# A two-layer decoder step on one core: compress units reordered around a layer norm, embedding tiles moved ahead of closing sums, attention pairs merged

## What was changed

In layer 0 the order of the compress units changes: the key and value units of the last three samples are regrouped, the mean moves behind unit 11, `stats` of the layer norm behind unit 14, and `spread` between the two halves of unit 15; the output of unit 15 is computed within the first pass of `pw2`. The stores of the convolution's state move behind the loads of the fourth page block. In both layers the embedding's first tile comes ahead of `stats` and its second ahead of `spread`, and the input of the gate is split chunk by chunk. The third weight block of the first MLP stage is split directly after the norm's root. In the attention the loads of the prompt's key and value rows get semaphores of their own and are issued apart, window keys are loaded one place earlier, and the two branches of a pair are merged for the first two query tiles (48 pairs in place of 64).

```diff
-            BLOCKS += [("win_k", _b)] + [("sel_pages", _b + 1)] * (_b + 1 < NB) + [("win_v", _b)]
+            BLOCKS += [(_s2, _b + 1) for _s2 in ("win_k", "sel_pages") if _b + 1 < NB] + [("win_v", _b)]
...
-UNITS = [(b, v) for b in range(NB - 2) for v in range(2)] + [(b, v) for v in range(2) for b in (NB - 2, NB - 1)]
+UNITS = [(b, v) for b in range(NB - 3) for v in range(2)] + [(b, v) for v in range(2) for b in range(NB - 3, NB)]
+UNIT_BANK = [(2, 0, 1, 3)[u % 4] for u in range(2 * NB)]
+UNIT_BANK[2 * NB - 3], UNIT_BANK[2 * NB - 1] = 3, 0
+OUT_BANK = [4 + u % 2 for u in range(2 * NB - 1)] + [1]
+LAST_K = UNITS.index((NB - 1, 0)) + 1
...
-PAIRS = [(c, r, n) for c in range(C) for n in range(PT) for r in range(2)]
-PER_C = 2 * PT
+PAIRS = [(c, rs, n) for c in range(C) for rs, n in [((0, 1), 0), ((0, 1), 1), ((0,), 2), ((1,), 2), ((0,), 3), ((1,), 3)]]
+PER_C = len(PAIRS) // C
...
+            def pair_rows(v):
+
+                sp.wait_ge(w_ready, W_OF["v_tok"] + v + 1)
+                for e in range(2):
+                    for later in range(2):
+                        sp.dma_start(kv_pairs[64 * later:64 * later + 64, 1 - v, e:e + 3:2, 0:SEQ - later],
+                                     kv_cmp[64 * e:64 * e + 64, 2 * v:2 * v + 2, later:SEQ]).then_inc(pairs_in[v], 16)
...
                 if (src, row) == ("w1", 0):
-                    sp.wait_ge(w_ready, W_OF["out"])
                     sp.wait_ge(act_freed, FREED[FIRST["kv_cmp"] + 3][1])
...
+                    pair_rows(0)
...
-                if (src, row) == ("cmp_pages", 1):
+                if (src, row) == ("cmp_pages", 3):
                     sp.wait_ge(glu_done, 2 * C)
                     sp.dma_start(out["conv_p"], conv_in[:, :, SEQ:EXT_P]).then_inc(conv_stored, 16)
...
                 if (src, row) == ("w1", 0):
+                    pair_rows(1)
                     sp.wait_ge(rot_done, 12)
                     sp.wait_ge(cmp_stored, 16 * 2)
-                    sp.dma_start(k_cmp_s, k_kept.rearrange("p b (g c) -> p b g c", g=2)).then_inc(cmp_in, 16)
-                    sp.dma_start(v_cmp_s, v_kept).then_inc(cmp_in, 16)
+                    sp.dma_start(k_cmp_s, k_kept.rearrange("p b (g c) -> p b g c", g=2)).then_inc(cmp_in[0], 16)
+                    sp.dma_start(v_cmp_s, v_kept).then_inc(cmp_in[1], 16)
...
                 for m in range(C):
                     if m == 1:
+                        stats(norm)
+                    elif m == 2:
                         spread(norm)
                     t = FIRST[f"ple{layer}"] + m
...
                 for half in range(2):
+                    if half == 1 and u == 2 * NB - 1:
+                        compress_out(u - 1)
+                        spread(1)
                     for j in range(8):
...
-            for u in range(2 * NB - 2):
+            for u in range(2 * NB):
                 if u < 2:
                     c_column(u)
                 compress(u)
-                if u >= 1:
+                if 1 <= u < 2 * NB - 1:
                     compress_out(u - 1)
...
-            for u in (2 * NB - 2, 2 * NB - 1):
-                compress(u)
-                compress_out(u - 1)
-            compress_out(2 * NB - 1)
-            stats(1)
-            spread(1)
-            dense("pw2")
+                if u == 2 * NB - 5:
+                    mean()
+                if u == 2 * NB - 2:
+                    stats(1)
+            pe.wait_ge(hid_ready, 2 * NB - 1)
+            pe.wait_ge(w2_out, 2 * NB - 1)
+            dense("pw2", beside=lambda: compress_out(2 * NB - 1))
             stats(2)
             spread(2)
             mlp(0)
-            stats(4)
             ple(0, 4)
...
-            pe.wait_ge(cmp_in, 16 * 2)
+            pe.wait_ge(cmp_in[0], 16)
...
             for v in range(2):
+                pe.wait_ge(pairs_in[v], 16 * 4)
...
+                for at, r in enumerate(rs):
+                    for e in range(2):
+                        part = slice(64 * e, 64 * e + 64)
+                        last = nc.tensor.matmul(ps[:, 2 * (i % 2) + e, at * (n + 1) * P:(at + 1) * (n + 1) * P],
+                                                q_rot[part, c, n * P:(n + 1) * P],
+                                                k_rot[part, 2 * r + c // 4, 0:(n + 1) * P], start=True, stop=True)
...
                 std(n)
+                split_weight(W_OF[f"up{layer}0"] + 2)
...
-            def ple(layer):
+            def ple(layer, update):
...
+                out_of(0)
+                out_of(1)
                 for m in range(C):
-                    p = tile(f"ple{layer}", m)
-                    nc.scalar.activation(halves(emb[:, m, :]), p, ACT.Copy).then_inc(act_freed, 1)
+                    hi_part(f"x{layer}", m, x[:, m, :], (x_ready, C * update + m + 1))
+                    if m + 2 < count:
+                        out_of(m + 2)
...
-                    if name is not None:
+                    if name.startswith("x"):
+                        lo_part(name, m, x[:, m, :])
+                    else:
                         hi, lo = split_input(name)
...
-            for m in range(C + 2):
-                if m < C:
-                    nc.vector.tensor_tensor(halves(y[:, m, :]), halves(y[:, m, :]), STAT, ALU.subtract).then_inc(centred, 1)
-                if m >= 2:
-                    add_square(1, m - 2)
+            for m in range(C):
+                nc.vector.tensor_tensor(halves(y[:, m, :]), halves(y[:, m, :]), STAT, ALU.subtract).then_inc(centred, 1)
+            for m in range(C):
+                add_square(1, m)
```

More of the change, by code:

```diff
@@ L177, with columns_of @@
 EARLY, LATE = list(range(C - 1)), [C - 1]
-PAIRS = [(c, r, n) for c in range(C) for n in range(PT) for r in range(2)]
-PER_C = 2 * PT
+PAIRS = [(c, rs, n) for c in range(C) for rs, n in [((0, 1), 0), ((0, 1), 1), ((0,), 2), ((1,), 2), ((0,), 3), ((1,), 3)]]
+PER_C = len(PAIRS) // C
+SCALED = [0]
+for _c, _rs, _n in PAIRS:
+    SCALED.append(SCALED[-1] + 2 * len(_rs))
+def columns_of(i):
+    _, rs, n = PAIRS[i]
+    return len(rs) * (n + 1) * P
 T_GROUPS = []
@@ L273, in program @@
         w1 = at_byte("w1", [P, 2, 16, P], ring_byte + 4 * BLK)
+        assert [PLACE[B_OF["w", W_OF["v_tok"] + v]][0] for v in range(2)] == [WB, 0]
         kv_pairs = at_byte("kv_pairs", [P, 2, KV, SEQ], ring_byte)
@@ L299, in program @@
         least = kvc_flat[:, 2128:2144]
-        nmax_p = kvc_flat[:, 2144:2152]
-        sum_p = kvc_flat[:, 2152:2160]
-        rec_p = kvc_flat[:, 2160:2168]
+        nmax_p = kvc_flat[:, 2144:2160]
+        sum_p = kvc_flat[:, 2160:2176]
+        rec_p = kvc_flat[:, 2176:2192]
         k_cmp_p = sb("k_cmp_p", [P, 2, 2, NCP])
@@ L638, in _ @@
                                gate_rows.rearrange("(b i) c -> i b c", i=DT)[:, :, at:at + 3]).then_inc(gate_moved, 16)
-            for i, (c, r, n) in enumerate(PAIRS):
+            for i, (c, rs, n) in enumerate(PAIRS):
                 pool.wait_ge(p_rec, i + 1)
                 for e in range(2):
[L642 to L645, removed]
+                    for at, r in enumerate(rs):
+                        rows = p_p[:, i % 4, e, at * (n + 1) * P:(at + 1) * (n + 1) * P]
+                        gate, col = 3 * (2 * c + e) + 1 + r, 4 * (i % 4) + len(rs) * e + at
+                        nc.gpsimd.tensor_scalar(rows, rows, rec_p[:, col:col + 1],
+                                                gates[:, n, gate:gate + 1], ALU.mult, ALU.mult).then_inc(p_scaled, 1)
             split_weights(W_OF["out"], len(W_END))
@@ L656, in block_there, with dense @@
                 pe.wait_ge(block_in[PLACE[i][1]], LOADED[i])
-            def dense(stage, norm=None):
+            def dense(stage, norm=None, beside=None):
                 name = INPUT[stage]
@@ L688, in dense @@
                         last = square_sums(mix[:, k, :], k == 0, k == C - 1)
+                    if beside is not None and k == C // 2:
+                        beside()
                 if norm is not None:
@@ L691, in dense @@
                 for m in range(2, dict((s[0], s[1]) for s in STAGES)[stage]):
+                    if m == 2 and beside is not None:
+                        pe.wait_ge(w2_out, 2 * NB)
                     if m % 2 == 0:
@@ L776, in compress @@
                 if u >= 4:
-                    pe.wait_ge(hid_ready, u - 3)
+                    pe.wait_ge(hid_ready, max([p for p in range(u) if UNIT_BANK[p] == UNIT_BANK[u]]) + 1)
                 w, chunks = (w1_k, w1_v)[v], cmp_pages_at(b).rearrange("p (k n) -> p k n", n=64)
                 for half in range(2):
+                    if half == 1 and u == 2 * NB - 1:
+                        compress_out(u - 1)
+                        spread(1)
                     for j in range(8):
                         at = 32 * v + 4 * j
-                        last = nc.tensor.matmul(ps[:, (2, 0, 1, 3)[u % 4], 0:252], w[:, 8 * half + j, :],
+                        last = nc.tensor.matmul(ps[:, UNIT_BANK[u], 0:252], w[:, 8 * half + j, :],
```

(106 more changed lines are left out.)

65 lines of the change are left out of this document (22 added, 43 removed).

## What the kernel has to compute

```python
for i in range(2):
    h = rms_norm(x, norm_g[i, 0])
    if i == 0:   # conv module: GLU, 31-tap depthwise convolution, then
        m = silu(layer_norm(conv(glu(h @ w_pw1)), ln_g, ln_b)) @ w_pw2 + b_pw2
    else:        # attention: compressed, selected and window branches, gated and added
        q, kc, vc, ks, vs, kw, vw, g = split(h @ w_in)
        kcc, vcc = compress(kc), compress(vc)      # silu(chunks @ w1 + c) @ w2, of cached pages for samples
        m = nsa_core(q, rope(q), sigmoid(g), kcc, vcc, ...) @ w_out
    x = x + rms_norm(m, norm_g[i, 1])
    f = square(relu(rms_norm(x, norm_g[i, 2]) @ w_ff1[i])) @ w_ff2[i]
    x = x + rms_norm(f, norm_g[i, 3])
    x = x + sigmoid(x @ w_ple_gate[i] + b_ple_gate[i]) * (p[i] @ w_ple[i])
```

## Where the time went without the edit

| what | value |
|---|---|
| median of three runs | 1828.74 us |
| the profiled execution: its own time, its span | 1830.59 us, 1828.8 us |
| granted TensorE clock, mean share of full speed | 0.967 |
| busy: TensorE (PE), weight loads (PEld) | 94%, 87% |
| busy: VectorE (DVE), ScalarE (ACT), GpSimd (POOL) | 41%, 34%, 33% |
| PE in the chain that ended last | 84% |
| last step of the convolution on VectorE ends | 229.3 us after the start |
| the mean's matmuls (L818) begin | 252.7 us |
| prompt pairs | about 1110 to 1263 us, 18.85 us for each of the inner head groups |
| within them, PE waiting for DVE at L1047 and for ACT at L1036 | 2.8 us in 7 waits, 2.5 us in 2 |
| one exponential of a pair (L1402 ACT) | 526 ns, 128 of them |
| first embedding tile of a layer (L715, 8 matmuls), the other seven | 2.14 us, 13.79 us |

### Profiler output for the unedited kernel

One profiled execution on the slowest core, in us unless ns is written; L12 is line 12 of the kernel. 1 busy time (PEld: TensorE's weight loads), 2 busy tenths in 40 slices (PEclk: granted clock), 3 DMA queues, 4 the chain that ended last, 5 costly groups with the idle time before them and its releaser, 6 DMA issues.

```text
span 1828.8 us, 31143 instructions
## 1 busy us (share of the span) xinstructions
PE 1721.0 (94%) x13303; PEld 1587.1 (87%) x13303; DVE 758.4 (41%) x1153; ACT 618.1 (34%) x972; POOL 600.8 (33%) x286
## 2 busy tenths in 40 slices
PE   6999999899999999998998878999889999999988
PEld 5997879799999999897998545556879999999978
DVE  4999933530212122455054656776161020312242
ACT  4211035432322223244222445775342231313232
POOL 4541322133334333232333003555313334343322
PEclk9998999899999999998999998999989999999999
DMA  7239603123332222121227771001212222222211
GB/s 246 93 106 143 214 19 120 70 92 139 116 115 71 92 71 91 47 93 70 82 76 248 253 247 48 2 1 48 82 47 93 70 93 75 87 92 70 93 54 68
DMA packets 61274, 180.07 MB, mean 98 GB/s; under 512 B 22850, under 2 KB 23762, under 8 KB 47250
## 3 DMA queue, kind: packets, MB, share of 16 engines
q1 hardware_dynamic: 60466, 177.18, 29.5%
q10 hardware_dynamic: 128, 0.88, 0.3%
q0 software_dynamic: 544, 0.03, 0.0%
HBM read 167.02 MB, written 16.45 MB: 100 GB/s over the span
## 4 chain that ended last, share of the span: by engine, by line
PE 84%; DVE 4%; SPq 3%; DMA 3%; ACT 2%; issue 2%; POOL 1%; ACTq 0%; DVEq 0%
PE ps L669 22%; PE ps L671 22%; PE ps L670 22%; PE ps L782 5%; PE ps L1036 2%; PE ps L1064 2%; PE ps L715 2%; PE ps L1047 2%; POOL w_lo L592 1%; DMA attn_t<-in_win 1%; SPq L536 1%; SPq L509 1%; DMA big<-v_kept 1%; PE ps L893 1%; ACT w_hi L1105 1%
## 5 line engine op out<-in xcount | busy, mean ns | idle before, releaser
L592 POOL TENSOR_TENSOR w_lo<-w_raw,w_hi 128x2048 fp32r<-128x2048 f32 x98 | 452.8, 4621 | 890.9 <-ACT w_hi L1105 890.9
L669 PE MATMUL ps<-ha,w_hi 128*128 128x288 f32 x1920 | 576.4, 300 | 29.9 <-DVE hb L1466 13.0
L670 PE MATMUL ps<-hb,w_hi 128*128 128x288 f32 x1920 | 572.5, 298 | 0.0
L671 PE MATMUL ps<-ha,w_lo 128*128 128x288 f32 x1920 | 572.1, 298 | 0.0
L669 PEld LDWEIGHTS ps<-ha,w_hi 128*128 128x128 f32 x1920 | 366.9, 191 | 37.5 <-issue 25.9
L670 PEld LDWEIGHTS ps<-hb,w_hi 128*128 128x128 f32 x1920 | 367.2, 191 | 0.0
L671 PEld LDWEIGHTS ps<-ha,w_lo 128*128 128x128 f32 x1920 | 367.1, 191 | 0.0
L669 PE MATMUL ps<-hid_hi,w_hi 128*128 128x288 f32 x1024 | 301.8, 295 | 0.0
L671 PE MATMUL ps<-hid_hi,w_lo 128*128 128x288 f32 x1024 | 301.7, 295 | 0.0
L670 PE MATMUL ps<-hid_lo,w_hi 128*128 128x288 f32 x1024 | 301.7, 295 | 0.0
L1105 ACT ACTIVATE w_hi<-w_raw 128x2048 fp32r<-128x2048 f32 x98 | 186.9, 1907 | 174.0 <-PE ps L671 165.1
(11 more groups left out here) (242 smaller groups left out, 1986.5 us busy)
## 6 DMA issues: line engine op xcount, KB each, us to landing
w_raw<-in_w SPq DMA_DIRECT2D x98, 1024.0 KB, 4.8
ring<-in_sel_pages SPq DMA_DIRECT2D x64, 256.0 KB, 4.0
ring<-in_cmp_pages SPq DMA_DIRECT2D x40, 256.0 KB, 4.5
attn_t<-in_win SPq DMA_DIRECT2D x16, 512.0 KB, 6.7
cmp_hb<-in_cmp_pages SPq DMA_DIRECT2D x16, 256.0 KB, 4.2
x<-in_x SPq DMA_DIRECT2D x4, 576.0 KB, 5.8
out_y<-x SPq DMA_DIRECT2D x8, 288.0 KB, 2.1
big<-in_cmp_pages SPq DMA_DIRECT2D x8, 256.0 KB, 4.1
```

Of the source, the lines that this page charges most:

```text
L592: nc.gpsimd.tensor_tensor(w_lo[j % 2][:, :], w_raw[:, k, :], w_hi[j % 2][:, :].bitcast(F32), ALU.subtract).then_inc(w_ready, 1)
L669: nc.tensor.matmul(to, wh, chunk(hi, k, a * HT, HT), start=k == 0, stop=False)
L670: nc.tensor.matmul(to, wh, chunk(lo, k, a * HT, HT), start=False, stop=False)
L671: return nc.tensor.matmul(to, wl, chunk(hi, k, a * HT, HT), start=False, stop=k == C - 1)
```

## Forecast, written ahead of the run

The prediction took TensorE, busy 94% of the span, to bound the kernel. Its terms, 6.8 + 8 + 8 + 4 + 8 + 3 = 38 us, were taken as 34 us, giving 1795 us, range 1777 to 1811 us.

## Measured

The edit saved 2.9% of the run time.

The kernel takes 1776.52 us after the change (median of 4 runs, 1773.21 to 1779.74) against 1830.34 us of before on the same chip (4 runs, 1827.53 to 1833.8). The ratio is 0.9705, with a 95% interval of 0.9679 to 0.9731: 54 us faster. The profiled execution has a span of 1775.0 us, and the mean granted clock rose from 0.967 to 0.981.

What follows compares the result with a forecast made beforehand.

Steps and rivals of the forecast that it cites:

- the prompt pairs: Attention's merged pairs: no TensorE product removed, waits in that loop only 2.8 and 2.5 us, so 3 us counted.
- The weight split: Weight block split early in the MLPs: meets two of the five waits for a low part, 4 us.
- The discount: Whole kernel: some of the 38 us sum will turn into new waits, so 34 us is taken.
- The stretch up to the pairs: Loads of compressed values (5.4 us wait) and window keys (4.6 us) start earlier: 8 us of the 10 won.
- The embedding tiles: Both layers: tiles ahead of the sums hide about 2.1 us each, gate input split by chunk some 2 us; 8 us.
- The late stores: Layer 0: state's stores behind the page loads spare the fifth sample's first unit its wait and slowness, about 6.8 us.
- The order around the layer norm: Layer 0: units 14 and 15 hide the norm's waits of 2.86 and 3.42 us; with slower matmuls behind, 8 us.
- The feared loss: Merged pairs: four exponentials in one step, 0.9 us more wait in 48 pairs, 43 us lost, near 1838 us; slower 0.04.

## Afterwards

### Why the prediction was wrong in its size

The prediction said 1795 us with a range of 1777 to 1811 us; the kernel takes 1776.52 us, 54 us less than before. The direction held, and so did the idea that TensorE bounds the kernel and that the change takes away what it waits for, in four of five places. In the fifth, the prompt pairs, it failed, and that is the largest gap: with the pairs taken apart again and all else left, the kernel took 1788.91 us, 12 us more, where 3 us had been counted. All other stretches but layer 0 were sized too small as well, the two weight splits most.

**The pairs: the step that failed.** The prediction counted 3 us, since the merging removes no product and TensorE's rows showed waits of only 2.8 and 2.5 us in that loop; it put the number of groups of matmuls at nothing. The stretch from the first scores to the output stage shrank from 159.4 to 146.9 us. Most of that is the fixed cost of a group, which counts as busy time of TensorE and shows as no wait: each change between scores, transposes and outputs costs 0.15 to 0.2 us. When the outputs of every pair were split into two groups, 48 added changes cost 7.4 us; 112 added waits that were already met cost nothing visible. Sixteen pairs fewer, at three changes each, make about 8 us by the lengths of the groups, 1.0 us in each of eight head groups. The Trainium skill says in "TensorEngine Tiling (Array Packing)", Key Properties, that "Changing tiling mode (not just tile) drains the TensorE"; the trace agrees in that weights of 64x128, 128x128 and 128x64 follow each other here and each change costs time, though no run separates a drain from another fixed cost of the change. The rest, about 0.7 us of the 1.74 us that an inner head group lost, is waiting ahead of the transposes. With only the first tile merged a head group lost 0.52 us, what the changes alone account for, and the transposes then waited 0.68 us in each inner head group for probabilities that GpSimd had yet to scale; with the second tile merged too this wait is gone. How that round trip divides among ScalarE, VectorE and GpSimd was not tested.

**The weight split: too small.** The prediction counted 2 us in each MLP, less than the wait of 2.8 us itself and nothing for what follows it. Without the early split the kernel took 1784.34 us, about 8 us more, in the traces 3.0 us in the first MLP and 4.3 us in the second. The wait of 2.8 us is the same in both; over the ten microseconds behind it the granted clock was 1.00 in the first and 0.84 in the second, where TensorE did 64 matmuls in place of 75.

**The discount: wrong in sign.** The prediction took its sum of 38 us down to 34 us for new waits. New waits did come, 4.8 us for the selected pages in the sample attention, in place of the 4.6 us for window keys, and in the profiled execution 5.7 us ahead of the layer norm's mean, but the gains were larger than counted. The stretch up to the pairs became 9.6 us shorter even so, where 8 us had been counted, as the wait for the compressed values fell from 5.4 to 0.6 us.

**The embedding tiles: a little too small.** The prediction counted 8 us for the embedding tiles moved ahead of the sums and the gate's input split early; the stretches around them became 5.4 and 5.5 us shorter. The wait for the sums fell from 2.50 to 0.56 us in each layer.

**Layer 0: near in both terms, partly hidden in the profile.** The late stores were to be worth 6.8 us: the fifth sample's first unit, which had waited 3.82 us and then taken 10.04 us, waits for nothing and takes 7.07 us. The order around the layer norm was to be worth 8 us. From the third compress unit to the statistics of `pw2` took 182.7 us before, 175.8 us with the late stores and the old order (one run), and 169.3 us with both changes in four of the runs that share this code: 6.9 us for the stores, 6.5 us for the order. But the profiled execution of the kernel after shows only 10.5 us for both together, as that stretch took 177.3 us there. Its first units ran at full clock, so TensorE reached the mean before the convolution was done, waited 1.69 and 3.98 us, and the granted clock fell to 0.80 over the next ten microseconds: the second half of the mean took 2.26 us in place of 1.13, the next unit 7.99 us in place of 6.96. The prediction had put the end of the convolution at 229.3 us, and there, within half a microsecond, it ends in seven of the eight traces; in this one its last step, on 128x64 elements, took 2.95 us in place of 0.25.

**The feared loss did not come.** The prediction's way to the other side was a merged pair that makes TensorE wait for four exponentials in one step, 0.9 us in each of 48 pairs. An inner head group became faster, 17.1 us in place of 18.85.

### What to carry to other kernels

Where small matmuls of different shapes alternate, a busy TensorE can hide a cost for each change of shape, here 0.15 to 0.2 us, and fewer, longer groups win it back. To find it, compare the time from the start of one group to the start of the next for groups of different size. The idle time of the weight loads points to such places too, but it also holds pauses behind wide matmuls that are no loss. Price a wait of TensorE together with the slower matmuls behind it, and take the clock there from the trace. Before an order is judged by one trace, check that the executions compared reached it at the same time and clock; executions of the same code differed here by up to 4.6 us at the statistics of `pw2`, against 6.5 us that the order is worth.

### What the runs showed of the hardware

**The clock at the first compress units varies from execution to execution of the same code.** Between 125 and 155 us, around two groups of 32 matmuls with one column, the granted clock was 1.00 in the profiled execution of the kernel after and 0.77, 0.89, 0.94, 0.77 and 0.83 in five runs with the same code up to there. An earlier arrival did not help: the execution at full clock reached the statistics of `pw2` at 324.05 us, the others, in the same order, at 322.58, 319.43, 319.64, 322.78 and 321.32 us, as they found the convolution done, or nearly. What sets the clock there was not tested.

**A GpSimd instruction held a VectorE one.** In the kernel after, VectorE's step at the end of the convolution (timeline: start, duration) took 2.95 us where it mostly takes 0.25:

```profile
229.05 2.95 DVE L1602 TENSOR_SCALAR big<-big,par 128x64 f32<-128x64 f32 x1
```

It ended at 232.0 us, with a weight split on GpSimd that had begun ahead of it:

```profile
227.45 4.50 POOL L610 TENSOR_TENSOR w_lo<-w_raw,w_hi 128x2048 fp32r<-128x2048 f32 x1 [7.91 <-ACT w_hi L1134]
```

The same step runs eight times in each of the eight traces. In all 17 cases in which it began while such a split ran, it ended within 0.1 us of the split's end (0.29 to 2.95 us); in the 47 others it took 0.25 to 0.26 us, also in the one where the split began 0.07 us behind it. The Trainium skill says in "SBUF — State Buffer", Who interferes with whom, that VectorE and GpSimd share a pair of ports, that a `tensor_scalar` can take it in its two-port modes, and that whoever comes second is then blocked until the first is done. The rows fit that; a run that moves only the split behind the convolution was not made.
